# Three small moves in a two-layer encoder step: the norm's squares and gate, one memory row, one sum of squares

**Profile.** One profiled execution on the slowest core, in us unless ns is written; L12 is line 12 of the kernel. 1 busy time (PEld: TensorE's weight loads), 2 busy tenths in 40 slices (PEclk: granted clock), 3 DMA queues, 4 the chain that ended last, 5 costly groups with the idle time before them and its releaser, 6 DMA issues.

```text
span 1882.0 us, 38137 instructions
## 1 busy us (share of the span) xinstructions
PE 1785.2 (95%) x16290; PEld 1652.7 (88%) x16290; DVE 1141.3 (61%) x1977; ACT 868.9 (46%) x1588; POOL 256.6 (14%) x222
## 2 busy tenths in 40 slices
PE   5998988899999999999999999889999999999997
PEld 5985776899889999999999667779987999999996
DVE  6687665454457765666467776655443776655653
ACT  5444545553346544444345355554533664444432
POOL 2020000200012222221100100001000232222201
PEclk9999999999999999999999999999999999999998
DMA  5200001453112222222231000123610312222221
GB/s 224 68 20 1 4 4 41 152 174 129 34 57 79 90 101 99 94 90 92 90 127 57 9 2 3 36 90 131 207 57 12 101 68 98 105 92 100 90 91 59
DMA packets 38760, 149.56 MB, mean 79 GB/s; under 512 B 4416, under 2 KB 4576, under 8 KB 36928
## 3 DMA queue, kind: packets, MB, share of 16 engines
q1 hardware_dynamic: 36288, 131.05, 20.3%
q0 software_dynamic: 2304, 16.06, 2.3%
HBM read 139.68 MB, written 7.41 MB: 78 GB/s over the span
## 4 chain that ended last, share of the span: by engine, by line
PE 79%; DVE 10%; ACT 7%; issue 2%; POOL 1%; DMA 1%; DVEq 0%; ACTq 0%; SPq 0%; POOLq 0%
PE PS L816 57%; PE PS L979 13%; PE PS L1008 5%; PE PS L998 1%; DVE wL L1885 1%; ACT wH L1402 1%; DVE wL L1889 1%; DVE hbL L2358 1%; PE PS L1256 1%; DVE stat L2250 1%; ACT hb L1402 1%; ACT L1402 1%; DVE xT L1915 1%; POOL sq L707 1%; ACT hH L1402 0%
## 5 line engine op out<-in xcount | busy, mean ns | idle before, releaser
L816 PE MATMUL PS<-hH,wH 128*128 128x272 f32 x1760 | 384.7, 300 | 32.7 <-DMA cst<-cst_in 16.1
L1402 ACT ACTIVATE wH<-ring 128x1024 fp32r<-128x1024 f32 (+1 forms) x294 | 261.6, 891 | 329.9 <-PE PS L816 270.3
L816 PE MATMUL PS<-hH,wL 128*128 128x272 f32 x1760 | 367.9, 290 | 0.0
L816 PE MATMUL PS<-hL,wH 128*128 128x272 f32 x1760 | 367.2, 290 | 0.0
L1889 DVE TENSOR_TENSOR wL<-ring,wH 128x1024 fp32r<-128x1024 f32 x182 | 230.7, 1269 | 187.9 <-ACT wH L1402 187.2
L816 PEld LDWEIGHTS PS<-hH,wH 128*128 128x128 f32 x1760 | 280.2, 190 | 48.7 <-issue 17.8
L816 PEld LDWEIGHTS PS<-hH,wL 128*128 128x128 f32 x1760 | 279.7, 190 | 0.0
L816 PEld LDWEIGHTS PS<-hL,wH 128*128 128x128 f32 x1760 | 278.2, 190 | 0.0
L979 PE MATMUL PS<-hbH,wH 128*128 128x272 f32 x784 | 227.1, 290 | 1.2 <-DVE hT L2414 0.9
L979 PE MATMUL PS<-hbH,wL 128*128 128x272 f32 x784 | 227.0, 290 | 0.0
L979 PE MATMUL PS<-hbL,wH 128*128 128x272 f32 x784 | 225.6, 288 | 0.0
(11 more groups left out here) (373 smaller groups left out, 3560.3 us busy)
## 6 DMA issues: line engine op xcount, KB each, us to landing
ring<-wall SPq DMA_DIRECT2D x238, 512.0 KB, 3.3
lw<-lw_in POOLq DMA_DIRECT2D x2, 1856.0 KB, 7.9
xT<-x_in SPq DMA_DIRECT2D x4, 544.0 KB, 6.3
y_out<-hT SPq DMA_DIRECT2D x8, 272.0 KB, 2.1
mem<-mem_in POOLq DMA_DIRECT2D x2, 1024.0 KB, 5.1
mks<-mks_in POOLq DMA_DIRECT2D x2, 1024.0 KB, 6.9
mvs<-mvs_in POOLq DMA_DIRECT2D x2, 1024.0 KB, 9.9
memk_out<-mkp POOLq DMA_DIRECT2D x2, 1024.0 KB, 6.2
```

The source lines that it names most:

```text
L816: return e.matmul(out, lhsT=a, rhs=b, start=start, stop=stop)
L1402: return e.activation(out, in_, f, **kw)
```

**Timings so far.**

- median of 3 runs: 1888.54 us (1884.87 to 1893.43)
- profiled execution, its own time: 1883.82 us
- its span in the profile: 1882.0 us
- TensorE busy: 1785.2 us (95%)
- VectorE busy: 1141.3 us (61%)
- ScalarE busy: 868.9 us (46%)
- GpSimd busy: 256.6 us (14%)
- mean granted TensorE clock: 0.991

**Computes.**

```python
def layer(x, pos, P, ...):
    x, new_state = token_mix(x, pos, P, ...)       # RG-LRU, RWKV-7 and latent attention, one output projection
    x = x + mem_attend(rmsnorm(x, P['norm_mem']), mem_k, mem_v, P['mem_w_q'], P['mem_w_o'])
    h = rmsnorm(x, P['norm_ffn'])
    x = x + jnp.square(jax.nn.relu(h @ P['ffn_w1'])) @ P['ffn_w2']
    return x, new_state
```

```python
    mu = jnp.mean(y, axis=-1, keepdims=True)
    var = jnp.mean(jnp.square(y - mu), axis=-1, keepdims=True)
    y = ((y - mu) * lax.rsqrt(var + GN_EPS)).reshape(B, S, RW_WIDTH) * P['rw_gn_w'] + P['rw_gn_b']
    ...
    y = (y + bonus.reshape(B, S, RW_WIDTH)) * g

    o = jnp.einsum('bhsm,bmhe->bshe', pr, mv)
    return jnp.einsum('bshe,hed->bsd', o, wo)

def rmsnorm(x, g):
    y = xf * lax.rsqrt(jnp.mean(xf * xf, axis=-1, keepdims=True) + EPS)
```

**Change tried.** The squares and the gate of the first half's norm stand in units 36 and 37 where they stood in 35 and 36; the sums stay in unit 34. In the memory attention the sixth row (index 5) is rounded and subtracted one step sooner, and the product of the fifth row with the second output tile goes from step 13 to step 16. In the feed-forward part TensorE's sum of squares goes from the third row of the second plain tile to its first, and ScalarE takes the reciprocal root ahead of the last two mixed blocks and not behind them.

```diff
-NORM_UNITS = (34, 35, 36)
+NORM_UNITS = (34, 36, 37)
...
-ROUND_AT = {0: 0, 1: 1, 2: 2, 3: 3, 9: 4, 15: 5, 21: 6}
-REST_AT = {1: 0, 2: 1, 3: 2, 4: 3, 10: 4, 16: 5, 22: 6}
+ROUND_AT = {0: 0, 1: 1, 2: 2, 3: 3, 9: 4, 14: 5, 21: 6}
+REST_AT = {1: 0, 2: 1, 3: 2, 4: 3, 10: 4, 15: 5, 22: 6}
 PRODUCT_AT = {3: (0, 0), 4: (0, 1), 5: (0, 2), 6: (0, 3), 7: (1, 0), 8: (1, 1), 9: (1, 2), 10: (1, 3), 12: (0, 4),
-              13: (1, 4), 17: (0, 5), 18: (1, 5)}
+              16: (1, 4), 17: (0, 5), 18: (1, 5)}
...
-                    if (i, k) == (1, 2):
+                    if (i, k) == (1, 0):
                         rms(3 * l + 2)
...
                     if st == "fp":
+                        if i == 1:
+                            rstd(3 * l + 2)
                         if i < 2:
                             mixed_up_hi(2 * i)
                             mixed_up_hi(2 * i + 1)
-                        if i == 1:
-                            rstd(3 * l + 2)
```

**Predicted.** The prediction took TensorE to bound the kernel, with time changing only through its waits. Terms of 1.0, 1.8 and 1.1 us summed to 3.9 us per layer, 7.8 us for two, giving 1881 us, range 1874 to 1887.5 us.

**After the run.** Change in run time: -0.79%.

The median went from 1888.91 us (six runs) to 1873.17 us (six runs, 1872.15 to 1878.38). The ratio is 0.9921, with a 95% interval from 0.9907 to 0.9935: 15.7 us between the medians, where 1881 us was forecast. The mean of the six runs after is 1874.69 us: four lie at 1872 to 1873 us and two at 1878 us, and these two have the lowest granted clock of the six (0.986 and 0.987, the others 0.991 to 0.993). The profiled execution took 1873.22 us against 1883.82 us before.

What follows compares the result with a forecast made beforehand.

Steps and rivals of the forecast that it cites:

- That TensorE bounds the kernel and each move is worth the wait that it shortens: Whole kernel: TensorE is busy for 1785.2 of 1882.0 us; the three moves only reorder instructions, for 3.9 us per layer.
- the time can change only through those waits: TensorE's waits, both layers: 3.3 us before the norm's squares, 6.8 us on rounded memory rows, 2.2 us on feed-forward evacuation.
- The norm's squares and gate one unit later: First half's norm: the 1.7 us wait per layer should go; after costs of the move, 1.0 us per layer kept.
- The shared bank: First half's norm: the gate shares its bank with a weighed head still to be evacuated, reducing the move's gain.
- the table loads: Beside the last recurrence group: pushed there with gated products; with the gate's bank wait, some 4 us per layer cost.
- the rival: Not faster: bank wait, table loads and gated products cost some 4 us per layer, ending at 1889 us; no separate chance.
- The sixth memory row rounded one step sooner: Memory attention: earlier rounding and a product of about 0.75 us inside the 2.21 us gap save 1.8 us per layer.
- The feed-forward sum a quarter tile sooner: Plain tiles: the root starts about 2 us sooner, covering TensorE's 1.1 us wait for the evacuation; 1.1 us per layer.
- The strongest way to no gain: Gate's bank wait, table loads and gated products cost some 4 us per layer; kernel ends at 1889 us; no separate chance.

**Why the prediction was wrong.**

The kernel became 15.7 us faster by the medians. The larger cause is that three waits of TensorE in each layer shrank or went, worth 9.9 us for two layers at full clock. The rest, some 3 to 6 us, is more than the waits' own length: the runs after have a higher granted clock (mean 0.990, against 0.987 in 18 runs of the kernel before), and filling the same waits, without shortening them, raised the clock and took 7 us off. The forecast of 1881 us had the first cause, undersized, and left out the second.

- That TensorE bounds the kernel and each move is worth the wait that it shortens: right. Instructions stayed the same, the three waits shrank or went, and the stretches became shorter by about what the waits lost.
- The step that failed is that "the time can change only through those waits", priced at their own length. With the waits of the old kernel kept, and unused matmuls put into them so that TensorE is not idle, the kernel took 1882.54 us against 1889.55 us: 7 us without bringing the end of a wait forward. Of six stretches that kept the 2.21 us wait for the sixth memory row (both layers of the kernel before, of the norm moved alone and of the feed-forward sum moved alone) five had half clock in the wait or behind it, and the wait cost 1.7 us there beyond itself on average; with the wait filled or nearly gone none of six had it. The forecast charged a wait once, at the length on the list of waits, and it can cost more. The Trainium skill, on the page "TensorE: Matmul & The Clock Gate" (section "What's actually happening"), says that the throttled state is the default and activity releases it. The filled waits agree: the median clock of the runs rose from 0.987 to 0.992.
- The norm's squares and gate one unit later, put at 1.0 us per layer: mis-sized, 1.6 us at full clock. The 1.7 us wait ahead of the squares went, as was said, and 1.1 us of waiting for the gated product went too, which was not counted. Against them came a wait of 1.2 us for turned probabilities, which ScalarE now writes behind the two table loads of the reciprocal root (1.28 us each), and 0.4 us until the sums of squares leave the shared bank. These four make 1.2 us; the other 0.4 us was not traced. The shared bank was named as the price; the table loads, named in the rival, were the larger one.
- The sixth memory row rounded one step sooner, put at 1.8 us per layer: 2.0 us. The wait went from 2.21 to 0.19 us.
- The feed-forward sum a quarter tile sooner, put at 1.1 us per layer: 1.35 us. The wait of 1.10 us is gone. Nearly all of the rest is what the list of waits leaves out: from the last pair of matmuls ahead of the wait to the next matmul 1.51 us passed, where the unbroken row now takes 0.25 us, so 1.26 us were saved there.
- Together the terms are 9.9 us in place of 7.8 us. By these sizes alone the kernel would have been near 1879 us and inside the range; the higher clock took the median to 1873.17 us, just outside its lower end of 1874 us. How far outside is partly chance: two of the six runs, at the lowest clocks, took 1878 us, and the mean is 1874.69 us.
- The strongest way to no gain, 4 us per layer for the shared bank, the table loads and the gated products pushed later: it did not come. The new waits are 1.2 us and 0.4 us per layer.

What stays open: how the 3 to 6 us divide over the three moves, and why the whole change, which removes these waits, gained less clock (mean of its runs 0.990) than the old kernel with the waits filled (0.992). With the norm moved alone the first layer still had a fall of the clock, 11 us long, and its stretch took 49.79 us against 45.90 us without one. The memory wait is the one whose falls are best shown by count. The 1.67 us wait ahead of the norm's squares was followed by half clock in only two of the six stretches that kept it idle, so its share of the gain is not shown.

**What to carry to other kernels.**

On a kernel that TensorE bounds, put two prices on a wait of TensorE: its length, and the matmuls behind it that may run at half clock. Look at the granted clock in the microseconds after each wait, not at the mean of the span, which was 0.991 before and 0.992 after in the two profiles here. Where a wait can't be removed, matmuls that nothing reads, laid inside it so that its end does not move, took the second price away in the memory attention and 7 us off the whole kernel here, by filling three waits per layer. And before a sum by waits is compared with a median, see whether the profiled execution is a typical one: that of before, at 1883.82 us, was faster than all of the first six runs, which reach up to 1893.68 us.

**What the runs showed of the hardware.**

- The price of a wait can show behind it. With the feed-forward part moved alone, TensorE came out of the 2.21 us memory wait at 528.29 us at full clock (2.4 GHz) and dropped to half (1.2 GHz) at about 529.2 us, for 7 us in which it had work. In the second layer of the kernel before, the clock fell at about 1446.5 us, inside the same wait, was at half when the wait ended at 1447.12 us, and stayed there until 1450.5 us.
- The same wait at the same place is followed by a fall in some executions only: in the first layer the 2.21 us memory wait had none in the profile of the kernel before, and 7 us of half clock in those of the norm moved alone and of the feed-forward sum moved alone. The times of one kernel go with its mean clock: 18 runs spread over 15 us (1879.39 to 1894.17 us), 1.24 us for each 0.001 of clock.
- One wait that the change leaves, 2.35 us until the second half's gated product is there, was followed by half clock in eleven of the twelve stretches of the six profiles (two layers each of the kernels before and after, of the three moves alone, and of the filled waits).
